# The ring's cast weights and the own slots over them at an address 64 bytes higher

## The diff under test

`whi` and `wlo`, all four buffers of each, lie 64 bytes further up; `raw` stays. The four own slots over them move by the same 64 bytes. The room for it was there already. Sizes, order, instructions and waits stay.

```diff
     SHIFT = 64
     place("ring", [P, 3 * RING, UNIT], F32)
     top[0] += 2 * SHIFT
-    raw, whi, wlo = ([at(f"{n}{s}", [P, UNIT], dt, lies_at(i, s)) for s in range(RING)]
+    raw, whi, wlo = ([at(f"{n}{s}", [P, UNIT], dt, lies_at(i, s) + SHIFT * (i > 0)) for s in range(RING)]
                      for i, (n, dt) in enumerate((("raw", F32), ("whi", F32R), ("wlo", F32R))))
...
-    slot_at = ([u + a for a in (0, 8192, 45056, 53248, 16384, 61440, 24576, 32768)] + [whi_at + 8192 * i for i in range(len(RING_SLOTS))]
+    slot_at = ([u + a for a in (0, 8192, 45056, 53248, 16384, 61440, 24576, 32768)] + [whi_at + SHIFT + 8192 * i for i in range(len(RING_SLOTS))]
                + [u + 86016] + [xh_at + 8192 * i for i in range(len(KEY_SLOTS))]
                + [raw_at + 8192 * i for i in range(len(RAW_SLOTS))] + [xh_at + 24576])
```

## The computation

```python
f = _swiglu(_rmsnorm(h, ffn1_pre_w[l]), ffn1_w1[l], ffn1_w2[l])   # (silu(gate) * up) @ w2
h = h + 0.5 * _rmsnorm(f, ffn1_post_w[l])
m = _token_mixer(_rmsnorm(h, mix_pre_w[l]), positions, w_in[l], ...)
```

## Where the time went without the edit

| | |
|---|---|
| median of three runs | 555.16 us |
| the profiled execution's own time | 557.24 us |
| its span (slowest core, core 2) | 555.5 us |
| spans of the cores | 552.8 to 555.5 us |
| PE, PEld, DVE, ACT, POOL busy | 97%, 78%, 63%, 45%, 18% |
| DMA | 105.9 MB, 190 GB/s over the span |

### One profiled run, no edit

The page is one execution under the profiler, slowest core; times in us unless marked ns, Lnnn a source line. Parts: engine busy times, 40 slices in busy tenths (PEclk is TensorE's granted clock), DMA queues, the critical chain, the costliest instruction groups (busy, mean ns, idle before and its releaser), DMA issues.

```text
span 555.5 us, 8688 instructions; the slowest of 8 cores (552.8 to 555.5 us)
## 1 busy us (share of the span) xinstructions
PE 539.2 (97%) x3374; PEld 432.3 (78%) x3374; DVE 347.5 (63%) x505; ACT 250.0 (45%) x467; POOL 100.3 (18%) x69
## 2 busy tenths in 40 slices
PE   9999999999999999999999999999999999999974
PEld 8878889999999999888888889879585766633421
DVE  3859999999999998873773233875671355200001
ACT  5744555666666665851222245554732355110010
POOL 0011454242333331000000000075431200000000
PEclk9999999999999999999999999999999999999999
DMA  8962045242424313527096252499896999999993
GB/s 216 274 225 77 17 136 152 77 153 77 148 81 126 104 44 110 148 96 222 31 338 207 90 197 75 149 278 327 250 281 196 320 335 335 337 313 287 335 335 126
DMA packets 23224, 105.90 MB, mean 191 GB/s; under 512 B 2704, under 2 KB 3088, under 8 KB 17296
## 3 DMA queue, kind: packets, MB, share of 16 engines
q1 hardware_dynamic: 23184, 105.35, 59.9%
HBM read 105.08 MB, written 0.26 MB: 190 GB/s over the span
## 4 chain that ended last, share of the span: by engine, by line
PE 77%; DVE 12%; DMA 6%; issue 3%; ACT 1%; DVEq 0%; POOL 0%; ACTq 0%; POOLq 0%
PE psum L313 20%; PE psum L315 20%; PE psum L314 20%; DMA wring<-w_own 6%; PE psum L1163 5%; PE psum L895 3%; PE psum L1090 2%; PE psum L792 2%; DVE hres L1528 1%; DVE swlo L435 1%; DVE hres L1641 1%; DVE wlo L507 1%; DVE fo L1633 1%; PE psum L593 1%; DVE xl L634 1%
## 5 line engine op out<-in xcount | busy, mean ns | idle before, releaser
L497 ACT ACTIVATE whi<-raw 128x1024 fp32r<-128x1024 f32 x43 | 45.1, 1056 | 71.5 <-PE psum L315 69.9
L313 PE MATMUL psum<-ah,whi 128*128 128x512 f32 (+1 forms) x197 | 72.4, 368 | 0.0
L314 PE MATMUL psum<-al,whi 128*128 128x512 f32 (+1 forms) x197 | 72.2, 366 | 0.0
L315 PE MATMUL psum<-ah,wlo 128*128 128x512 f32 (+1 forms) x197 | 72.2, 366 | 0.0
L313 PE MATMUL psum<-xch_t,swhi 128*128 128x256 f32 x256 | 71.0, 277 | 1.0 <-ACT psum L1235 1.0
L314 PE MATMUL psum<-xcl_t,swhi 128*128 128x256 f32 x256 | 70.8, 277 | 0.0
L315 PE MATMUL psum<-xch_t,swlo 128*128 128x256 f32 x256 | 70.8, 277 | 0.0
L507 DVE TENSOR_TENSOR wlo<-raw,whi 128x1024 fp32r<-128x1024 f32 x36 | 44.0, 1229 | 40.2 <-ACT whi L497 39.8
L313 PE MATMUL psum<-xh,whi 128*128 128x512 f32 (+1 forms) x160 | 58.7, 367 | 1.2 <-DVE xl L634 1.2
L315 PE MATMUL psum<-xh,wlo 128*128 128x512 f32 (+1 forms) x160 | 57.2, 358 | 0.0
L314 PE MATMUL psum<-xl,whi 128*128 128x512 f32 (+1 forms) x160 | 57.2, 357 | 0.0
(11 more groups left out here) (250 smaller groups left out, 1048.2 us busy)
## 6 DMA issues: line engine op xcount, KB each, us to landing
wring<-w_own SPq DMA_DIRECT2D x45, 1024.0 KB, 14.5
raw<-w_ffn SPq DMA_DIRECT2D x32, 512.0 KB, 5.1
stage<-w_pairs SPq DMA_DIRECT2D x32, 512.0 KB, 4.7
wring<-w_own SPq DMA_DIRECT2D x8, 768.0 KB, 17.1
raw<-w_kv SPq DMA_DIRECT2D x11, 512.0 KB, 5.7
wring<-w_own SPq DMA_DIRECT2D x4, 640.0 KB, 10.1
raw<-w_ffn SPq DMA_DIRECT2D x8, 256.0 KB, 6.7
hres<-x_t SPq DMA_DIRECT2D x8, 256.0 KB, 8.3
```

The source lines that it names most:

```text
L313: e.matmul(dst, lhs_hi, rhs_hi, start=start, stop=False, skip_group_check=True)
L314: e.matmul(dst, lhs_hi, rhs_lo, start=False, stop=False, skip_group_check=True)
L315: return e.matmul(dst, lhs_lo, rhs_hi, start=False, stop=stop, skip_group_check=True)
L497: e.activation(whi[n0 % RING][:], raw[n0 % RING][:], ACT.Copy).then_inc(S["hi_ready"], 1)
```

## On the chip

The kernel now needs 0.76% more time.

The changed kernel takes 558.33 us (median of four runs, 557.94 to 560.75) against 554.98 us before on the same chip (553.83 to 555.53). The ratio is 1.0076, with a 95% interval from 1.0055 to 1.0097: slower by 3.35 us between the medians, by 3.1 to 5.4 us over the interval. The profiled execution took 560.75 us, its span is 558.9 us on core 4. In the later batches of experiments every run, of the kernel before too, had some cores at a lower granted clock, so those times are compared only with each other and the trace is read where the clock is full.

A forecast was written before the change was run, and what follows sets the result against it. The prediction took TensorE to bound the kernel where the change acts. 810 matmuls at 6 ns each save 4.9 us, so 555.2 less 4.9 gives about 550.3 us, range 547.0 to 555.5 us.

The forecast's parts named there:

- Where the change acts: From 235 to 355 us TensorE is busy without a gap, DMA share 0.40 to 0.53; only the matmuls' pace counts.
- That a move of 64 bytes changes the pace: 256-column products: every 0.114 us with weights 64 bytes off a 128-byte boundary, every 0.120 us with weights on it.
- That 512 columns gain the same 6 ns: Products with whi and wlo as weights: 6 ns saved once per matmul, with 512 columns too.
- the 810 matmuls in its sum: Matmuls on whi and wlo weights, 26 to 65, around 70 and 235 to 355 us: 6 ns each, 4.9 us saved.
- The further 390: Matmuls between 355 and 435 us: would give 2.3 us, little of it counted because DMA engines show 0.9 or more.
- The mechanism behind the 6 ns: At TensorE's operand fetch: weights and moving operand from the same half of a 128-byte line cost 6 ns per matmul.
- The way to the other side: Pace unaffected; from 435 us transfers into four moved own slots cost 2 to 3% more, adding 0.5 to 1 us: 556.0 us.

## Afterwards

### Why the prediction was wrong

**The main cause.** The kernel became slower by 0.76% because TensorE's matmuls with 512 moving columns, when their weights in whi and wlo lie 64 bytes further from the moving operand, start every 233 ns instead of every 227 ns, at full clock and with nothing more waited for. The plain part of w1 lost 1.8 us (67.6 to 69.4 us) and w2 of the first half-step 2.9 us (121.1 to 124.0 us). With every tile of the kernel moved by the same 64 bytes, so that the distances are the old ones, w2 took 121.1 us again, and the first product behind all the ring's work started at 467.4 to 468.3 us on the cores at full clock, as before (467.4 to 468.2), where the changed kernel starts it at 470.8 to 472.0 us.

**Where the change acts: right.** The prediction said that TensorE bounds these stages and that only the matmuls' pace counts. TensorE stays busy through 235 to 355 us, no wait is added, and the casts keep their durations.

**That a move of 64 bytes changes the pace: right, for 256 columns about half of what it said.** It read 120 ns for products of 256 columns with weights on a boundary and 114 ns with weights off it, and took the address for the reason. With the change the ring's own products of 256 columns came every 113 to 119 ns, 116.5 ns on average from 119.8: 3.3 ns won, not 6. That was an inference from two regions of the kernel, and its direction held.

**That 512 columns gain the same 6 ns: wrong, and the step that failed.** The prediction said the price is paid "once for each matmul, with 512 columns too". No row compared the two placements with 512 columns. The runs show the other sign: 5 to 6.6 ns lost on each of the 825 matmuls with 512 columns whose weights are the ring's tiles and about 2 ns on each of the 120 in which those tiles move, together 5.5 us, against some 3 ns won on 270 with 256 columns, 0.9 us. Of the 810 matmuls in its sum some 680 had 512 columns. The further 390 that it saw between 355 and 435 us, and counted at almost nothing, were 276 by the trace.

**The mechanism behind the 6 ns: half right.** The prediction named it the price of fetching both operands from the same half of a 128-byte line. That the distance counts and not the weights' own alignment is shown: with both operands moved 64 bytes off the boundary, the paces were 227 and 120 ns as with both on it. But a price for the same half does not describe it: the equal half is the better one with 512 columns, and with whi and wlo moved by 128 bytes against ah, w2 came every 232.5 ns, not 227. A change of 256 bytes, made between the ring and xh, gave 227 and 120 ns in the key and value products. So with 512 columns the distance counts modulo 256 bytes, as far as four values (0, 64, 128, 256) can show; with 256 columns 128 bytes paced like none (119 and 120 ns). What in the chip does this was not found.

The Trainium skill, on the page "TensorE: Matmul & The Clock Gate", section "Step-by-step: what each phase is for", has two independent read ports, so that loading the next weights does not take read bandwidth from the running matmul. These runs speak against that for this form (float32r, 512 or 256 columns, a load for each matmul): only the distance between the two operands differs, and the pace differs by 3% or more, 227 and 233 ns, or 120 and 113 to 118 ns. The Trainium skill's section "Back-to-back issue gap" on the same page gives N/2.4 + 2.5 ns at full clock for the isolated gap, 216 ns for 512 columns, and about 131 ns for a sustained stream of loads and matmuls with 512 columns; the best pace here is 227 ns. The measurements decide.

**The way to the other side: wrong in its reason.** It put a slowdown on transfers into moved own slots. With every tile, the own slots among them, 64 bytes off and distances kept, no time was lost, and the matmuls on own weights keep their pace (w1 of the second half-step takes 39 us from its first to its last start, before and after the change). The loss lay in the very stages that were to gain.

**What hid a part of the loss.** The block products took 1.3 us less, 0.9 us of it because two waits of TensorE near 88 and 98 us were gone once w1 ended later. Before the last stage 3.9 us were lost in all; the waits for own weights there fell from 6.4 to 4.4 us in the profiled runs, which hides some more. The runs' medians differ by 3.35 us.

### What to carry to other kernels

Where TensorE ran matmul after matmul with a weight load each, as here in float32r, the distance between weights and moving operand was worth 3% of the pace with 512 columns (227 or 233 ns) and up to 5% with 256 (120 or 114 ns), and the distance that was good for one was bad for the other. Read the start-to-start intervals of each form in the trace, and take a saving seen with one number of columns to another only once a row shows it. A small move of one tile should be judged against all tiles it meets: when xh and the ring alone were moved by 64 bytes, the block products, which pair tiles there with tiles in the large area, lost 4 us (154.6 to 158.6).

### What was not expected of the hardware

- The duration of a matmul in the trace hides it: the weight loads stay at 188 ns and the matmuls' own durations change little (389 to some 393 to 398 ns), while the interval from start to start goes from 227 to 233 ns.
- The intervals settle into repeating patterns: 226, 227, 227 ns in w2 before; 231 and 235 or 236 ns in turn after. In the block products of the kernel before, core 2 has 130 intervals of 117 to 119 ns from 99 us on and then 113 or 114 ns from 114 us on, with no wait at the switch, while core 7 runs the same matmuls at the same addresses at 113 or 114 ns throughout. So a pace depends on something besides the addresses.
- With the roles turned (xh as weights, whi and wlo moving), the change made the intervals mostly 226, 229, 231 or 232 ns, 229 ns on average, from 227.
